# Key and value projections of a decoder layer as seven-product pairs

**Profiler page.** How to read it: one execution, slowest core, us unless ns; L and a number is a source line. 1 busy time by engine, 2 the same in 40 slices (tenths; PEclk the granted TensorE clock), 3 DMA queues, 4 the chain that set the end, 5 groups by cost and what they waited for, 6 DMA issues and landing times.

```text
span 883.4 us, 16960 instructions
## 1 busy us (share of the span) xinstructions
PE 873.1 (99%) x7094; PEld 435.0 (49%) x7094; DVE 524.3 (59%) x987; ACT 193.8 (22%) x392; POOL 55.1 (6%) x80
## 2 busy tenths in 40 slices
PE   8999999999999999999999999999999999999997
PEld 7888754456555554463444443333344343343433
DVE  4666968995777877784434444534344444534456
ACT  1314200023245731151111011111111111111122
POOL 2011210232200000020000000000000000000010
PEclk9999999999999999999999999999999999999999
DMA  8644889955144169967999999999999999999931
GB/s 261 261 169 156 214 220 294 260 168 191 30 161 165 41 217 366 418 254 316 425 427 428 427 428 428 428 428 428 428 428 428 428 428 427 429 428 428 422 141 49
DMA packets 70240, 275.49 MB, mean 312 GB/s; under 512 B 11529, under 2 KB 15226, under 8 KB 45370
## 3 DMA queue, kind: packets, MB, share of 16 engines
q1 hardware_dynamic: 68032, 268.63, 75.8%
q0 software_dynamic: 2016, 6.29, 3.9%
q10 hardware_dynamic: 154, 0.06, 0.0%
HBM read 269.99 MB, written 1.84 MB: 308 GB/s over the span
## 4 chain that ended last, share of the span: by engine, by line
PE 96%; DVE 2%; ACT 1%; issue 1%; POOL 0%; DVEq 0%; POOLq 0%; ACTq 0%
PE bank L1575 25%; PE bank L1092 24%; PE bank L1554 13%; PE bank L1211 9%; PE bank L1524 5%; PE bank L1537 5%; PE bank L1680 3%; PE bank L1165 2%; PE bank L1069 2%; PE bank L1591 1%; PE bank L1482 1%; PE bank L1493 1%; PE bank L1470 1%; PE bank L1410 1%; ACT arena L774 1%
## 5 line engine op out<-in xcount | busy, mean ns | idle before, releaser
L1575 PE MATMUL bank<-arena 128*32 128x512 f32 x2048 | 225.9, 592 | 0.3 <-issue 0.3
L1092 PE MATMUL bank<-arena 128*128 128x512 f32 x344 | 153.8, 595 | 0.0
L1575 PEld LDWEIGHTS bank<-arena 128*32 128x32 f32 x2048 | 66.0, 110 | 151.8 <-issue 151.8
L1554 PE MATMUL bank<-arena 128*32 128x512 f32 x1024 | 116.5, 595 | 0.5 <-ACT arena L999 0.5
L1092 PEld LDWEIGHTS bank<-arena 128*128 128x128 f32 x344 | 63.7, 190 | 74.0 <-issue 73.8
L1211 PE MATMUL bank<-actT,arena 128*128 128x256 f32 x352 | 78.0, 380 | 0.0
L2368 DVE COPY arena<-bank 128x512 f32<-128x512 f32 x32 | 22.1, 692 | 81.9 <-PE bank L1554 81.9
L997 ACT ACTIVATE arena<-bank 128x256 f32<-128x256 f32 x32 | 12.3, 384 | 266.6 <-PE bank L1575 266.6
L1211 PEld LDWEIGHTS bank<-actT,arena 128*128 128x128 f32 x352 | 66.0, 190 | 9.0 <-issue 0.4
L2353 DVE SCALAR_TENSOR_TENSOR arena<-arena,gslot,bank 128x256 f32<-128x256 f32 x32 | 15.4, 480 | 88.6 <-ACT arena L997 88.6
L1092 PE MATMUL bank<-arena,actT 128*128 128x512 f32 x144 | 65.0, 595 | 0.0
(11 more groups left out here) (335 smaller groups left out, 1020.6 us busy)
## 6 DMA issues: line engine op xcount, KB each, us to landing
arena<-in_we_gate SPq DMA_DIRECT2D x32, 2048.0 KB, 14.0
arena<-in_we_up SPq DMA_DIRECT2D x31, 2048.0 KB, 18.3
arena<-in_we_down SPq DMA_DIRECT2D x29, 2048.0 KB, 17.3
arena<-in_w_in SPq DMA_DIRECT2D x16, 2048.0 KB, 9.8
arena<-in_w_in SPq DMA_DIRECT2D x6, 1024.0 KB, 7.7
arena<-in_we_down SPq DMA_DIRECT2D x6, 1024.0 KB, 7.2
arena<-in_w_branch_gdn SPq DMA_DIRECT2D x2, 2048.0 KB, 7.7
arena<-in_w_branch_fox SPq DMA_DIRECT2D x2, 2048.0 KB, 7.6
```

The costliest lines, as they stand in the source:

```text
L1092: ins = t.matmul(o[:, :], lhs[:, c, :], rhs[:, c, :], start=fresh and c == 0, stop=c == HC - 1, skip_group_check=not fresh)
L1554: ins = t.matmul(bank[4 + j][i * CAP:i * CAP + CAP, :], hidT[:, c, i * CAP:i * CAP + CAP], d_in[s][:, i % 2, c * D + WT * j:c * D + WT * j ...
L1575: ins = t.matmul(bank[4][i * CAP:i * CAP + CAP, :].rearrange("t (m f) -> t m f", m=2), xg[:, c, i * CAP:i * CAP + CAP], gu_in[s][:, :, i % ...
```

**Old kernel.**

| | us |
|---|---|
| median of three runs | 885.4 |
| the profiled execution, its own time | 885.31 |
| its span | 883.4 |
| TensorE matmul busy | 873.1 (99%) |
| VectorE busy | 524.3 (59%) |
| ScalarE busy | 193.8 (22%) |
| GpSimd busy | 55.1 (6%) |

**Task.**

```python
xn = rms_norm(h, norm_mix[i])
proj = jnp.einsum('bsd,de->bse', xn, w_in[i])          # 256 x 1024 by 1024 x 9248
gdn_qkv, gdn_z, gdn_a, gdn_b, fox_qkv, fox_f, merge = split_cols(proj, IN_SPLITS)
qkv = jax.nn.silu(causal_depthwise_conv(gdn_qkv, conv_w[i]))   # 4 taps along the tokens
q_a = l2_norm(qkv[..., :GDN_QK]...)                     # 8 heads of 128
k_a = l2_norm(qkv[..., GDN_QK:2 * GDN_QK]...)
v_a = qkv[..., 2 * GDN_QK:]...
o_a = gated_delta_rule(q_a, k_a, v_a, log_alpha, beta)
```

**Patch.** The four tiles of keys (two) and values (two) become two more pairs, `k` and `v`, ahead of the Fox pairs. They stay in channel layout: a block product is sixteen matmuls of a 128x128 weight block against 128 tokens. All four weight sums of each are made by VectorE. The result is put together in SBUF buffers (`raw`), so the convolution of these channels reads from there: ScalarE makes the first tap, VectorE the other three. ScalarE also takes over the subtraction and clamp of the decay differences (`differences`). The key products, the transposes of keys and values, and the small steps beside them find new places in the streams, and the DMA sum of the second Fox pair is queued after the boxing of the blocks.

```diff
-        wtiles = [(w_in2, C_QKV + WT * t, f"qkv.{2 * t + 1}") for t in range(6)]
+        wtiles = [(w_in2, C_QKV + WT * t, f"qkv.{2 * t + 1}") for t in range(2)]
+        wtiles += [(w_in2, C_QKV + WT * t, "k" if t < 4 else "v") for t in range(2, 6)]
...
+CHANNEL_ORDER = ((K_, 1, ["gb.0", "tq.0.0"]), (K_, 5, ["gb.1", "tq.1.0"]), (K_, 2, ["gb.2", "tq.0.1"]), (K_, 6, ["gb.3", "tq.1.1"]),
+                 (K_, 3, []), (K_, 7, []), (K_, 4, []),
+                 (V_, 1, []), (V_, 5, ["tq.0.3", "tq.1.3"]), (V_, 2, []), (V_, 6, []), (V_, 3, ["tq.0.2", "tq.1.2"]),
+                 (V_, 7, ["kk.0", "kk.1", "kk.2", "kk.3"]), (V_, 4, ["bbT"]))
...
             for t in range(3, len(wtiles) - 1):
-                if t == W_PAIRED:
+                if t == W_PAIRED + 2 * F0_ + 1:
+                    wait_filled(sp, "k.D")
                     begin_sum(F0_)
-                if t == W_PAIRED + 3:
+                if t == W_PAIRED + 2 * F2_ + 1:
+                    box_blocks()
                     sp.wait_ge(qkss, 8)
                     begin_sum(F2_)
-                if t == W_PAIRED + 4:
-                    box_blocks()
+                if t == W_PAIRED + 2 * F4_:
...
+            def channel_product(o, tokens, w, fresh):
+
+                for i in range(4):
+                    for c in range(HC):
+                        ins = t.matmul(o[:, i * P:i * P + P], w[:, c, i * P:i * P + P], tokens[:, c, :], start=fresh and i + c == 0, stop=c == HC - 1, skip_group_check=not fresh or i > 0)
+                return ins
...
-            for c2 in range(12):
+            for c2 in range(4):
...
-            for p, k, names in FOX_ORDER:
+            for p, k, names in CHANNEL_ORDER + FOX_ORDER:
                 product(p, k)
                 for name in names:
                     beside(name)
...
+            def first_taps(c):
+                for ct in (2 * c, 2 * c + 1):
+                    w = cols[:, R_CONV + 72 + ct:R_CONV + 72 + ct + 1]
+                    ins = a.activation(qkvT[:, ct, :], raw[ct // 4 % 2][:, ct % 4, :], ACT.Copy, scale=w)
+                ins.then_inc(tapped, 1)
+
+            def differences(j):
+                nm = f"gb.{j}"
+                act.wait_ge(gstat, 1)
+                wait_filled(act, nm)
+                for i in range(4):
+                    b = 4 * j + i
+                    ins = a.activation(dT[:, b, :], ps(nm)[:, i * P:i * P + P], ACT.Relu, bias=gb[:, b:b + 1], scale=-1.0)
...
+            def later_taps(c):
+                dve.wait_ge(tapped, CONV_ORDER.index(c) - 3)
+                for s in range(1, 4):
+                    for i in range(2):
+                        ct = 2 * c + i
...
+                        ins = v.scalar_tensor_tensor(out=dst, in0=raw[ct // 4 % 2][:, ct % 4, 0:S - s], scalar=wcol, in1=dst, op0=ALU.mult, op1=ALU.add)
...
+            token_sums(LEFT[K_])
+            convolve(2)
...
+            weight_sum(K_, 1)
...
+            convolve(3)
...
+            weight_sum(K_, 3)
+            weight_sum(K_, 2)
+            square_sum(0)
+            weight_sum(K_, 4)
...
+            join(K_, 3)
...
+            join(K_, 7)
+            later_taps(6)
+            join(K_, 4)
+            later_taps(7)
+            weight_sum(V_, 1)
+            weight_sum(V_, 3)
+            weight_sum(V_, 2)
+            later_taps(4)
+            weight_sum(V_, 4)
+            later_taps(5)
...
```

More of the change, by code:

```diff
@@ L47, in bc @@
     return v.to_broadcast(shape)
[L51 to L62, removed]
+TQ_ORDER = ((0, 0), (0, 1), (1, 0), (1, 1), (3, 0), (3, 1), (2, 0), (2, 1))
+CONV_ORDER = (0, 1, 2, 3, 6, 7, 4, 5, 10, 11, 8, 9)
+PAIRED = ("k", "v", "f0", "f2", "f4", "z", "m0", "m2", "ya", "yf", "wo")
+K_, V_, F0_, F2_, F4_, Z_, M0_, M2_, YA_, YF_, WO_ = range(11)
+LEFT = (0, 0, 0, 0, 1, 1, 1, 1, 2, 3, 4)
+FOX_BANKS, SIDE_BANKS = (1, 2, 7), (3, 4, 5, 6, 0)
+CHANNEL_ORDER = ((K_, 1, ["gb.0", "tq.0.0"]), (K_, 5, ["gb.1", "tq.1.0"]), (K_, 2, ["gb.2", "tq.0.1"]), (K_, 6, ["gb.3", "tq.1.1"]),
+                 (K_, 3, []), (K_, 7, []), (K_, 4, []),
+                 (V_, 1, []), (V_, 5, ["tq.0.3", "tq.1.3"]), (V_, 2, []), (V_, 6, []), (V_, 3, ["tq.0.2", "tq.1.2"]),
+                 (V_, 7, ["kk.0", "kk.1", "kk.2", "kk.3"]), (V_, 4, ["bbT"]))
+FOX_ORDER = ((F0_, 1, ["bb.0", "bb.1", "bb.2", "bb.3"]), (F0_, 2, []), (F0_, 5, []), (F0_, 6, []), (F0_, 3, ["tq.0.5", "tq.1.5"]),
+             (F0_, 7, ["qk.0", "qk.1"]), (F0_, 4, []), (F2_, 1, ["tq.0.4", "tq.1.4"]), (F2_, 5, ["qk.2", "qk.3"]), (F2_, 2, []), (F2_, 6, []),
+             (F2_, 4, []), (F2_, 3, []), (F2_, 7, []),
+             (F4_, 1, []), (F4_, 5, []), (F4_, 2, []), (F4_, 6, []), (F4_, 4, []), (F4_, 3, []), (F4_, 7, []))
 BLOCKS = ((0, 0), (0, 1), (1, 1), (1, 0))
@@ L70 @@
 ALL_BANKS, PAIR_BANKS, HEAD_BANKS = tuple(range(8)), (0, 1, 2), (3, 4, 5, 6, 7)
+Z_BANKS = (7, 5, 1, 2, 3, 4, 6, 0, 7, 5, 1)
 LAST_BANKS = (1, 2, 3, 4, 5, 6, 7, 0)
@@ L77, in bank_fills @@
     f += ["qkv.0", "cols", "smallT", "qkv.1", "small", "qkv.2", "cum", "qkv.3", "gbT"]
[L78 to L82, removed]
+    for p, k, beside in CHANNEL_ORDER:
+        if k in OPENS:
+            f += [f"{PAIRED[p]}.{OPENS[k]}"]
+        f += beside
     g = [(name, ALL_BANKS) for name in f]
@@ L88, in bank_fills @@
         g += [(b, SIDE_BANKS) for b in beside]
-    g += [(name, ALL_BANKS) for name in ("cT", "z.A", "z.C", "P5", "X5", "V5", "z.B", "P6.0", "P6.1")]
-    g += [("V6.0", (0,)), ("V6.1", (1,))]
+    f = ["cT", "z.A", "z.C", "P5", "X5", "V5", "z.B", "P6.0", "P6.1", "V6.0", "V6.1"]
+    g += [(name, (b,)) for name, b in zip(f, Z_BANKS)]
     f = ["z.D"]
@@ L283, in quarters @@
             return [at(lo + HC * P * i, HC * P).rearrange("p (c t) -> p c t", c=HC) for i in range(4)]
-        left = [actT, oT, ofT, mixT]
-        tok = [quarters(lo) for lo in (R1 + 4096, RZ, R1, R2 + 4096)]
-        wdif = [at(lo, HC * WT).rearrange("p (c n) -> p c n", c=HC) for lo in (TX, RZ, R1, R1, R1, TV, TPB, R1 + 2048)]
+        left = [actT, actT, oT, ofT, mixT]
+        tok_at = (RF + 2048, RF + 5120)
+        tok = [[at(lo + HC * P * i, HC * P).rearrange("p (c t) -> p c t", c=HC) for lo in tok_at for i in range(2)]]
+        tok += [quarters(lo) for lo in (R1 + 4096, RZ, R1, R2 + 4096)]
+        raw = [prob(lo, 8).rearrange("p (c n) t -> p c (n t)", n=NT) for lo in (RF + 1024, RF + 4096)]
+        wdif = [at(lo, HC * WT).rearrange("p (c n) -> p c n", c=HC) for lo in (TX, R2 + 4096, TX, RZ, R1, R1, R1, TV, TPB, R1 + 2048)]
         wdif.append(spare.rearrange("p (c n) -> p c n", c=HC))
         holes = (RF + 1536, RF + 3840)
-        m1 = [at(lo, WT) for lo in (TMT + 2 * P, TV, RZ, TMT + 1536, R1 + 3072, holes[0], holes[0], R2 + 4096, TDT)]
-        m5 = [at(lo, WT) for lo in (TMT + 2 * P + WT, TV + WT, RZ + WT, TPB + 1024, R1 + 3584, holes[1], holes[1], R2 + 4608, TDT + WT)]
+        m1 = [at(lo, WT) for lo in (RF, RF, TMT + 2 * P, TV, RZ, TMT + 1536, R1 + 3072, holes[0], holes[0], R2 + 4096, TDT)]
+        m5 = [at(lo, WT) for lo in (RF + WT, RF + WT, TMT + 2 * P + WT, TV + WT, RZ + WT, TPB + 1024, R1 + 3584, holes[1], holes[1], R2 + 4608, TDT + WT)]
         rdiag_made, early_loaded = sem("rdiag_made"), sem("early_loaded")
@@ L326, in program @@
         h_ready = sem("h_ready")
-        sig_ready = sem("sig_ready")
-        gates_ready = sem("gates_ready")
+        tapped = sem("tapped")
+        taps_done = sem("taps_done")
         p_loaded, plen_loaded = sem("p_loaded"), sem("plen_loaded")
@@ L387, in program @@
         wtiles += [(w_out[0], WT * j, "wo") for j in range(2)]
-        W_QKV, W_PAIRED = 0, 6
+        W_QKV, W_PAIRED = 0, 2
+        ASSISTED = (F0_, F2_, F4_)
         def halves_of(p):
@@ L396, in sums_made @@
         def sums_made(p, k):
-            return 2 * p + (2, 4).index(k) + 1 if p < Z_ else 2 * Z_ + 4 * (p - Z_) + (1, 3, 2, 4).index(k) + 1
+            helped = len([q for q in ASSISTED if q < p])
+            return 4 * p - 2 * helped + ((2, 4) if p in ASSISTED else (1, 3, 2, 4)).index(k) + 1
         def first_sum(p, j):
@@ L410, in result, with shaped, turned_waits @@
         def result(p, n, j):
-            dst, lo = ((fox, 0), (fox, D), (fox, 2 * D), (zs, 0), (merge, 0), (merge, D), (mix, 0), (mixf, 0))[p]
+            if p < F0_:
+                return raw[j][:, :, n * P:n * P + P]
+            dst, lo = ((fox, 0), (fox, D), (fox, 2 * D), (zs, 0), (merge, 0), (merge, D), (mix, 0), (mixf, 0))[p - F0_]
             return dst[:, n, lo + WT * j:lo + WT * j + WT]
+        def shaped(p, v):
+            return v.rearrange("p (a b) -> p a b", a=4) if p < F0_ else v
+        def turned_waits(name):
+            j = int(name.split(".")[2])
+            return max(CONV_ORDER.index(2 * j), CONV_ORDER.index(2 * j + 1)) + 1
         block = ctx.enter_context(nc.Block())
@@ L700, in add_first @@
             def add_first(p):
-                pool.wait_ge(sum1_begun, 16 * (p + 1))
+                pool.wait_ge(sum1_begun, 16 * (p - F0_ + 1))
```

(241 more changed lines are left out.)

39 lines of the change are left out of this document (5 added, 34 removed).

**Forecast.** The prediction took TensorE's back-to-back matmuls from 28 to 140 us as the bound. It summed -5.2 us of TensorE work, +4 and +2.5 us of waits to +1.3 us, giving 886.7 us, range 881.9 to 890.2.

**Outcome.** New time over old: 1.0021, so close to no change.

| | before | after |
|---|---|---|
| median, us (sixteen runs of each) | 885.48 (884.89 to 885.78) | 887.39 (885.57 to 888.26) |
| ratio, 95% interval | | 1.0021 [1.0013, 1.0028] |
| the profiled execution, its own time | 885.31 | 888.26 |
| its span | 883.4 | 886.5 |
| TensorE matmul busy | 873.1 | 871.7 |

The kernel is slower by 1.9 us, 0.2%. The mean granted clock of the sixteen goes from 0.996 to 0.999, and the two at 0.999 are the two fastest (885.57 and 885.97 us).

A forecast was written before the change was run, and what follows sets the result against it.

The forecast's parts named there:

- TensorE saves 5.2 us: Key and value pairs: fourteen products of sixteen 128-column matmuls take 50.1 us against 55.3 us, about 5.2 us less TensorE work.
- TensorE waits about 4 us for the value pair's first weight sum: Before the value pair's second product: TensorE has 7.1 us of products, VectorE 10 us of work; a 4 us wait.
- A second wait of about 2.5 us for the DMA sum of the second Fox pair: Sum queued behind the boxing is ready 32 to 37 us after the value pair's last product, wanted at 32; 2.5 us.
- The solve on VectorE starts some 3 us later: VectorE's solve starts about 3 us later, inside its slack of some 4 us, adding nothing to the sum.
- What TensorE loses is carried to the end: The +1.3 us sum reaches the kernel's end, since expert loads wait for TensorE to free their slots.
- The strongest way to the other side: VectorE catches up through earlier idle time, DMA sum in time: 1.5 us of waits, 881.7 us; faster by over 0.2%, 0.28.
- The total and its sign: Whole kernel: +1.3 us; chances: slower 0.52, within 0.2% 0.20, faster by over 0.2% 0.28.

**Why the prediction was right, and where its sum was not.**

The change makes the kernel slower by 1.9 us because one weight sum stands too late in VectorE's order. TensorE waits 3.7 us for it before the value pair's second product, and then works at half the granted clock for some 3 us. With that one sum moved ahead of two chunks of taps and a join, and nothing else changed, the kernel took 881.94 us instead of 887.39, and 885.5 before the change.

The prediction said 886.7 us, slower by about 1.3; 887.39 us was measured. Its steps:

- TensorE saves 5.2 us with fourteen products of sixteen 128-column matmuls in place of eight chunks of 256-column ones. Right by the pace: a product takes 3.57 us, fourteen 50.0 us, against 55.3. It is less than the eighth that the count of columns would give (6.9 us), since a 128-column record takes 111.6 ns where half of a 256-column one is 108 ns. The Trainium skill, "TensorE: Matmul & The Clock Gate", section "Wait — 56ns, not 53.3ns?", has a small fixed cost for each matmul; these rows agree in kind. Not all of it arrives: with the sum moved and no wait left, TensorE came to the transposes of the Fox decays 4.1 us sooner than before (176.18 against 180.30 us) after a start 0.4 us later, so 4.5 us; where the other 0.8 went was not followed.
- TensorE waits about 4 us for the value pair's first weight sum, since VectorE has some 10 us of work ahead of that sum's end and TensorE only 7.1. Right: 3.69 us, in that place, for that reason.
- What the sum lacked there: after the pause the granted clock was 0.50, the level of 1.2 GHz, and the product took 5.44 us instead of 3.57. With the pause filled by useless transposes, the sum still coming at its old time, the clock stayed at 1.00, the product took 3.81 us and the kernel 885.42 us: 1.6 us are the clock's by the product, at most 2.0 by the kernel's time. The Trainium skill, "TensorE: Matmul & The Clock Gate", section "Part 1: The HAM clock gate", lets the engine's own activity choose between 1.2 and 2.4 GHz; the trace and this run agree.
- A second wait of about 2.5 us for the DMA sum of the second Fox pair, queued behind the boxing of the blocks. Wrong: no wait came. The boxing took 3.4 us from first store to reload where the trace of before showed 7.5, and the sum landed 0.9 us before the product that needs it began.
- The solve on VectorE starts some 3 us later, inside a slack of 4 us. The size was about right (144.21 against 141.58 us, 2.6), the slack was not: the profiled execution loses 1.6 us in short waits and gaps between 194 and 255 us, of which the trace of before has none. Of these, 1.1 us go with a weight load that SyncE issues behind the eight transfers that bring the solved blocks back: one of those issues took 2.04 us instead of 0.49. In the profiled execution of the kernel with the whole pause filled, the solve was just as late against TensorE, but that issue took 0.49 us and the 1.1 us were not lost. So the late solve alone does not cost them; why the issue is longer in the other executions was not tested. The last 0.5 us, at a join at 253 us, are there in each of the five changed kernels traced. A run with the first sum moved that also made six weight sums ahead of the solve over a sixteenth of their columns only, some 12 us less work on VectorE, kept the waits.
- What TensorE loses is carried to the end. Right: at 255 us it is 3.1 us behind the kernel before, and the profiled span is 3.1 us longer.
- The strongest way to the other side was put at 881.7 us, with VectorE catching up and the DMA sum in time. The DMA sum was in time, but VectorE did not catch up by itself; the kernel with the moved sum came to that time, 881.94 us, by another order.

So the main wait was read rightly, in place, cause and size. The total and its sign came by luck: with the second wait gone, the prediction's own terms give -5.2 + 3.7 = -1.5 us, a faster kernel. It became slower by what the sum did not have: 1.6 to 2.0 us of clock, 0.8 us of saving that did not arrive, and later waits, 1.6 us in the profiled execution, which is the slowest of the sixteen.

**What to carry to other kernels.**

When work moves from TensorE to VectorE, add up VectorE's queue from the last product it must join to the next sum that TensorE needs, and compare it with TensorE's own work in between. An engine that is free on average (VectorE was 61% busy) can still be almost 4 us late at one point, and here one moved line mended it. A pause of TensorE is to be costed with the clock behind it: here 3.7 us of waiting cost 5.5. A round trip by DMA taken from one place of a trace is not a constant: the same four stores and reload took 7.5 us in one schedule and 3.4 in another. And look at what stands in a DMA queue behind a transfer that waits for another engine: a weight load behind the solved blocks went with a wait of TensorE for 0.5 us, some 20 us later.

**What the runs showed of the hardware.**

The granted clock fell only after the pause had ended: TensorE worked from 74.88 us at full clock for over a microsecond, then at half from about 76.3 to about 79.7 us. With 2.0 us of the pause left in place of 3.7, the traced execution kept full clock, and the runs spread from 884.95 to 887.33 us; with 0.35 us left, seven of eleven lay within 0.5 us. One of SyncE's issues for the same 64 KB transfer took 0.49 us in two traced executions and 1.8 to 2.04 us in four.
